# Reordering the period of the recurrent part in a one-core decoder kernel

## The edit

- The key logarithm (`ln`) goes ahead of the output's centring and variance (`cen`, `var`).
- The two exponentials on ScalarE leave `scan` and become steps of their own: the first at the end of the period, the second (with the key exponential `norm`) at the start of the next.
- `km` goes from the end of the period into the start of the next, behind level products 3.
- `bo` is split: TensorE's sums stay close to their place, VectorE's product becomes `bon`, behind `fin` and the output products `fo`, which now stand together behind the state operands.
- The first state step `ch` 0 goes from the start of a period to the end of the one before; the sample steps and the first item's exponentials are placed anew.
- The sample score sums `sisum` go from before the second value row tile to behind it.

Hunks that only rename a step in the engines' tables are left out.

```diff
@@ -120,7 +120,7 @@
 FIRST_ITEM = {12: (("derive", 0),), 22: (("place", 0), ("lmix", 0)), 23: (("lmix", 1), ("lshift", 0)),
               24: (("lshift", 1), ("ltanh", 0), ("scale", 0, 0)), 25: (("ltanh", 1), ("scale", 0, 1), ("shift", 0, 0)),
               26: (("square", 0), ("scale", 0, 2), ("shift", 0, 1)), 27: (("ss", 0), ("ln", 0), ("shift", 0, 2)),
-              28: (("norm", 0), ("gate", 0)), 29: (("scan", 0),), 30: (("km", 0), ("fin", 0, 0)),
+              28: (("norm", 0), ("gate", 0)), 29: (("scan", 0), ("exp", 0, 0), ("exp", 0, 1)), 30: (("km", 0), ("fin", 0, 0)),
               31: (("fin", 0, 1), ("fin", 0, 2))}
@@ -169,11 +169,13 @@
                 b.add(("col", slab, m, n), by[m])
         b.last_of_slab[slab] = len(b.by) - 1
-    def token_rows(slab, by, first=1, ahead=None):
+    def token_rows(slab, by, first=1, ahead=None, amid=lambda: None):
         for t in range(first if ahead is None else ahead):
             b.add(("row", slab, t), by)
         b.add(("part", slab), by)
-        for t in (first, TQ, *range(first + 1, TQ)):
+        b.add(("row", slab, first), by)
+        amid()
+        for t in (TQ, *range(first + 1, TQ)):
             b.add(("row", slab, t), by)
         b.last_of_slab[slab] = len(b.by) - 1
@@ -191,9 +193,7 @@
     for k in range(2):
         b.add(("sindex", k), "act")
     b.add(("row", SL_V, 0), "act")
-    for k in range(2):
-        b.add(("sisum", k), "dve")
-    token_rows(SL_V, "act", 1, 0)
+    token_rows(SL_V, "act", 1, 0, lambda: [b.add(("sisum", k), "dve") for k in range(2)])
     token_rows(SL_V + 1, "act")
     for s in range(SL_Q, SL_RW + 7):
         cols(s)
@@ -241,17 +241,18 @@
 RW_PERIOD = (
-    ("ch", "c", 0), ("lp", "b", 3), ("fo", "d", 0), ("fin", "a", 0), ("ch", "c", 1), ("lx", "b", 3), ("fo", "d", 1),
-    ("fin", "a", 1), ("ch", "c", 2), ("bo", "a"), ("lp", "b", 4), ("zg", "d"), ("out", "d", 3), ("out", "d", 4), ("fin", "a", 2), ("fo", "d", 2), ("scale", "p", 0), ("ch", "c", 3),
+    ("exp", "a", 1), ("norm", "a"), ("lp", "b", 3), ("km", "a"), ("ch", "c", 1), ("rstd", "d"), ("split", "t", 1), ("fin", "a", 0), ("lx", "b", 3),
+    ("ch", "c", 2), ("lp", "b", 4), ("zg", "d"), ("bo", "a"), ("fin", "a", 1), ("out", "d", 3), ("out", "d", 4), ("fin", "a", 2),
+    ("fo", "d", 0), ("fo", "d", 1), ("fo", "d", 2), ("bon", "a"), ("scale", "p", 0), ("ch", "c", 3),
     ("tl", "a", 0), ("tl", "a", 1), ("lx", "b", 4), ("shift", "p", 0), ("mxl", "d"), ("scale", "p", 1), ("ch", "c", 4), ("tl", "a", 2),
     ("tl", "a", 3), ("lp", "b", 5), ("shift", "p", 1), ("sm", "a", 0), ("ch", "c", 5), ("zshift", "z0"), ("sm", "a", 1), ("lx", "b", 5),
     ("am", "a"), ("scale", "p", 2), ("shift", "p", 2), ("gate", "p"), ("ch", "c", 6), ("wz", "b"), ("xi", "a"), ("square", "p"),
-    ("zgate", "z0"), ("bv", "a"), ("y", "c"), ("split", "s", 0), ("ch", "c", 7), ("out", "c", 0), ("lp", "a", 1), ("ss", "p"), ("zscan", "z0"), ("cen", "c"), ("out", "c", 1),
-    ("gh", "b"), ("scan", "p"), ("lx", "a", 1), ("zsquare", "z0"), ("var", "c"), ("out", "c", 2), ("km", "p"), ("zkm", "z0"), ("ry", "b"), ("lp", "a", 2),
-    ("ln", "p"), ("zln", "z0"), ("rstd", "c"), ("norm", "p"), ("znorm", "z0"), ("lx", "a", 2), ("zfin", "z0"), ("split", "s", 1))
-RW_SAMPLE = {("fin", 0): "ztl", ("fin", 1): "zsm", ("fin", 2): "zload", ("tl", 1): "za2", ("tl", 3): "zx", ("sm", 1): "zwt",
-             ("am",): "zws", ("xi",): "zy", ("bv",): "zst", ("lp", 1): "zcen", ("scan",): "zvar", ("lx", 1): "zout", ("km",): "zrstd",
-             ("lp", 2): "zfo", ("lx", 2): "zmxl"}
+    ("zgate", "z0"), ("bv", "a"), ("y", "c"), ("split", "s", 0), ("ch", "c", 7), ("out", "c", 0), ("lp", "a", 1), ("ss", "p"), ("zscan", "z0"),
+    ("ln", "p"), ("cen", "c"), ("out", "c", 1), ("lx", "a", 1), ("scan", "p"), ("gh", "b"), ("zsquare", "z0"), ("zln", "z0"), ("var", "c"),
+    ("out", "c", 2), ("lp", "a", 2), ("exp", "p", 0), ("zkm", "z0"), ("ry", "b"), ("ch", "b", 0), ("lx", "a", 2), ("zbo", "z0"), ("zexp", "z0"))
+RW_SAMPLE = {(2, "lp", 3): ("zfin",), (2, "bo"): ("ztl",), (2, "bon"): ("zsm",), (2, "fin", 2): ("zload",), (2, "tl", 1): ("za2",),
+             (2, "tl", 3): ("zx",), (2, "sm", 1): ("zwt",), (2, "am"): ("zws",), (2, "xi"): ("zy",), (2, "bv"): ("zst",), (2, "lp", 1): ("zcen",),
+             (2, "lx", 1): ("zout",), (2, "gh"): ("zvar",), (2, "exp", 0): ("zrstd",), (3, "lx", 3): ("zfo",), (3, "tl", 1): ("zmxl",)}
 def rw_order():
@@ -265,15 +266,15 @@
                 if k == 1:
                     steps.append((kind, 0))
                 continue
-            if who == "s":
-                if k == NI + 1:
+            if who in "st":
+                if k == NI + 1 + "st".index(who):
                     steps.append((kind, *x))
                 continue
-            if not 0 <= items[who] < NI or (kind == "out" and items[who] != NI - 1) or (kind == "fin" and k == 1):
+            first = k == 1 and who == "a" and kind in ("fin", "norm", "exp", "km")
+            if not 0 <= items[who] < NI or (kind == "out" and items[who] != NI - 1) or first:
                 continue
             steps.append((kind, items[who], *x))
-            if k == 2 and (kind, *x) in RW_SAMPLE:
-                steps.append((RW_SAMPLE[kind, *x], 0))
+            steps += [(name, 0) for name in RW_SAMPLE.get((k, kind, *x), ())]
     return steps
@@ -1386,11 +1387,13 @@
                     act.wait_ge(filled, plan.number(("bo", i - 1)) + 1)
                 act.activation(TM, KS, ACT.Square, scale=KKP[:, i // 2:i // 2 + 1]).then_inc(sq_ready, 1)
-            def scan(i):
-                act.wait_ge(ll_ready, i + 1)
-                ll = LL.rearrange("p (n t) -> p n t", t=C)
-                act.activation(EX[:, :, 1:C + 1], ll, ACT.Exp, scale=-DC)
-                act.activation(E2, LL, ACT.Exp, scale=DC).then_inc(exp_ready, 1)
+            def exp(i, n):
+                if n == 0:
+                    act.wait_ge(ll_ready, i + 1)
+                    ll = LL.rearrange("p (n t) -> p n t", t=C)
+                    act.activation(EX[:, :, 1:C + 1], ll, ACT.Exp, scale=-DC)
+                if n == 1:
+                    act.activation(E2, LL, ACT.Exp, scale=DC).then_inc(exp_ready, 1)
             def ln(i):
                 emptied(act, ("ss", i))
@@ -1464,18 +1467,16 @@
                 b = wait_job(act, ("zzg", 0))
                 act.activation(flat(ZGG), b[:, 0:P], ACT.Copy).then_inc(freed["act"], 1)
-            def zscan(_):
+            def zexp(_):
                 act.wait_ge(zll_ready, 1)
                 act.activation(ZE1, ZLL, ACT.Exp, scale=-DC)
                 act.activation(ZE2, ZLL, ACT.Exp, scale=DC)
-                act.activation(ZE3, ZE3, ACT.Exp, scale=-DC).then_inc(zexp_ready, 1)
+                act.activation(ZE3, ZE3, ACT.Exp, scale=-DC)
+                act.activation(ZN, ZN, ACT.Exp, scale=-0.5).then_inc(zexp_ready, 1)
             def zln(_):
                 emptied(act, ("zss", 0))
                 link(act.activation(ZN, ZN, ACT.Ln))
-
-            def znorm(_):
-                act.activation(ZN, ZN, ACT.Exp, scale=-0.5).then_inc(zn_ready, 1)
             def wsplit(n):
                 split(SL_OUT + n)
@@ -1596,7 +1597,7 @@
                 link(dve.tensor_tensor(KM, KM, KS, ALU.mult))
                 dve.scalar_tensor_tensor(TM, RS, RKP[:, c], KM, ALU.mult, ALU.mult).then_inc(rk_ready, 1)
-            def bo(i):
+            def bon(i):
                 b = wait_job(dve, ("bo", i))
                 dve.tensor_tensor(BON[:, i % 3, :], b[:, :], VS, ALU.mult).then_inc(freed["dve"], 1)
@@ -1745,11 +1746,12 @@
                 dve.tensor_tensor(ZSQ, RZ, wide(RKP), ALU.mult)
                 link(dve.tensor_tensor(ZKM, ZKM, KZ, ALU.mult))
                 dve.tensor_tensor(ZSQ, ZSQ, ZKM, ALU.mult).then_inc(zrk_ready, 1)
+
+            def zbo(_):
                 b = wait_job(dve, ("zbo", 0))
                 dve.tensor_tensor(ZBON, b[:, 0:P].rearrange("p (c t) -> p c t", t=NS), VZ, ALU.mult).then_inc(freed["dve"], 1)
             def zfin(_):
-                dve.wait_ge(zn_ready, 1)
                 dve.wait_ge(zexp_ready, 1)
                 link(dve.tensor_tensor(ZKK, ZKK, ZN, ALU.mult))
                 link(dve.tensor_tensor(ZBE, ZKK, ZA[:, 4:8], ALU.mult))
@@ -2680,9 +2682,10 @@
                 b = open_bank(pe, ("row", w, TQ))
                 mm(b[0:NS, 0:SLAB], SUM4, part, True, True).then_inc(filled, 1)
-            def token_rows(w, lo, hi, part, first=1):
+            def token_rows(w, lo, hi, part, first=1, amid=lambda: None):
                 sample_part(w, lo, hi)
                 rows(w, lo, hi, ts=(first,))
+                amid()
                 sample_sum(w, part)
                 rows(w, lo, hi, ts=range(first + 1, TQ))
@@ -2745,11 +2748,13 @@
                     last = mm(b[32 * g:32 * g + 32, 0:(PAST if k == 0 else NS)], QIB[:, g, :], rhs, True, True)
                 last.then_inc(filled, 1)
             rows(SL_V, xl, xh, ts=(0,))
-            pe.wait_ge(srl_weighted, 1)
```

(29 more changed lines are left out.)

## The computation

```python
def rwkv7_group(p, w0, w_up, a0, a_up, g_up, k_k, k_a, r_k, gn_g, gn_b, wkv0):
    ...
    w_log = -jax.nn.softplus(-(w0 + jnp.tanh(wd) @ w_up)) - 0.5
    decay = jnp.exp(-jnp.exp(w_log.astype(jnp.float32)))
    a = jax.nn.sigmoid(a0 + ad @ a_up)
    g = jax.nn.sigmoid(gd) @ g_up
    ...
    kk = heads(k * k_k)
    kk = kk * lax.rsqrt(jnp.maximum(jnp.sum(kk * kk, axis=-1, keepdims=True), 1e-24))
    k = heads(k * (1 + (a - 1) * k_a))
    r, v, a, decay = heads(r), heads(v), heads(a), heads(decay)

    def step(S, inp):
        r_t, w_t, k_t, v_t, kk_t, a_t = inp
        sa = jnp.einsum('bhij,bhj->bhi', S, -kk_t)
        S = (S * w_t[:, :, None, :] + sa[..., None] * (kk_t * a_t)[:, :, None, :]
             + v_t[..., None] * k_t[:, :, None, :])
        return S, jnp.einsum('bhij,bhj->bhi', S, r_t)
    ...
    mu = jnp.mean(y, axis=-1, keepdims=True)
    var = jnp.mean(jnp.square(y - mu), axis=-1, keepdims=True)
    yn = ((y - mu) * lax.rsqrt(var + GN_EPS)).reshape(B, T, RW_W) * gn_g + gn_b
    bonus = (jnp.sum(r * k * r_k, axis=-1, keepdims=True) * v).reshape(B, T, RW_W)
    out = (yn + bonus) * g
```

## Where the time went without the edit

| | us |
|---|---|
| median of 3 runs | 1659.16 (1650.93 to 1659.87) |
| the profiled execution's own time | 1654.71 |
| its span | 1653.0 |
| TensorE busy (PE) | 1547.9 (94%) |
| TensorE weight loads (PEld) | 1205.8 (73%) |
| VectorE busy (DVE) | 1144.9 (69%) |
| ScalarE busy (ACT) | 732.2 (44%) |
| GpSimd busy (POOL) | 270.5 (16%) |
| chain that ended last | PE 82%, DVE 8%, ACT 4%, issue 3%, SPq 2%, DMA 1% |

### Profiler output for the unedited kernel

How to read it: one execution, slowest core, us unless ns; L and a number is a source line. 1 busy time by engine, 2 the same in 40 slices (tenths; PEclk the granted TensorE clock), 3 DMA queues, 4 the chain that set the end, 5 groups by cost and what they waited for, 6 DMA issues and landing times.

```text
span 1653.0 us, 41536 instructions
## 1 busy us (share of the span) xinstructions
PE 1547.9 (94%) x17667; PEld 1205.8 (73%) x17667; DVE 1144.9 (69%) x2453; ACT 732.2 (44%) x1288; POOL 270.5 (16%) x188
## 2 busy tenths in 40 slices
PE   6999999998998797889879999999999999999998
PEld 4577666664677576667657976788888888888887
DVE  3699999988767656777732589988888886100046
ACT  5743232114678446656564125455555554322100
POOL 2332111003221111211213100000000001322100
PEclk9999999998999788988889999999999999999999
DMA  8123122225530204000104210121222222821001
GB/s 304 53 78 127 34 73 83 91 94 174 156 104 21 72 3 130 23 22 23 53 5 170 90 68 26 54 76 52 78 78 92 90 78 75 346 78 52 27 30 78
DMA packets 53874, 138.84 MB, mean 84 GB/s; under 512 B 17594, under 2 KB 24506, under 8 KB 46362
## 3 DMA queue, kind: packets, MB, share of 16 engines
q1 hardware_dynamic: 52602, 135.13, 23.9%
q0 software_dynamic: 1088, 1.05, 0.2%
HBM read 106.44 MB, written 29.72 MB: 82 GB/s over the span
## 4 chain that ended last, share of the span: by engine, by line
PE 82%; DVE 8%; ACT 4%; issue 3%; SPq 2%; DMA 1%; DVEq 0%; ACTq 0%
PE bank L2616 78%; PE bank L2780 2%; DVE arena L2279 1%; PE bank L1078 1%; PE bank L1023 1%; SPq L971 1%; DVE arena L2996 1%; DVE arena L2313 0%; DMA arena<-oht 0%; ACT L1452 0%; PE bank L1982 0%; SPq L830 0%; SPq L834 0%; DVE arena L1695 0%; DVE arena L2291 0%
## 5 line engine op out<-in xcount | busy, mean ns | idle before, releaser
L2616 PE MATMUL bank<-arena 64*64 64x64 f32 (+11 forms) x16960 | 1463.5, 281 | 93.3 <-ACT arena L1425 19.4
L2616 PEld LDWEIGHTS bank<-arena 128*128 128x128 f16 (+7 forms) x16960 | 1128.1, 123 | 427.5 <-issue 134.0
L3036 DVE TENSOR_SCALAR_CACHE_REDUCE arena<-arena 128x384 bf16<-128x384 f32 (+6 forms) x231 | 196.9, 917 | 1.2
L3165 POOL TENSOR_TENSOR arena<-arena 128x2048 f16<-128x2048 f32 x32 | 130.7, 4086 | 405.6 <-ACT arena L2823 392.5
L2822 ACT ACTIVATE arena<-arena 128x2048 f16<-128x2048 f32 x32 | 61.0, 1905 | 159.6 <-PE bank L2616 136.1
L2839 ACT ACTIVATE arena<-bank 128x352 f32<-128x352 f32 x72 | 33.1, 462 | 184.3 <-PE bank L2616 184.3
L1829 POOL TENSOR_TENSOR arena<-arena 128x512 f32<-128x512 f32 x40 | 55.1, 1385 | 259.6 <-PE bank L2616 129.6
L2473 POOL COPY arena<-arena 128x2 f32<-128x2 f32 x22 | 22.5, 1021 | 426.5 <-DVE arena L2413 326.7
L2444 DVE COPY arena<-bank 128x256 f32<-128x256 f32 x4 | 1.7, 424 | 121.5 <-PE bank L2616 121.5
L2136 ACT ACTIVATE arena<-arena 128x1024 f16<-128x1024 f32 x76 | 65.9, 938 | 35.7 <-DVEq L2304 35.7
L2191 ACT ACTIVATE arena<-bank 128x264 f32<-128x264 f32 x114 | 43.4, 389 | 79.3 <-PE bank L2616 79.3
(11 more groups left out here) (292 smaller groups left out, 1457.5 us busy)
## 6 DMA issues: line engine op xcount, KB each, us to landing
arena<-slabs SPq DMA_DIRECT2D x53, 1024.0 KB, 4.8
arena<-kcache SPq DMA_DIRECT2D x32, 256.0 KB, 2.9
arena<-vcache SPq DMA_DIRECT2D x32, 256.0 KB, 3.0
prw<-arena SPq DMA_DIRECT2D x42, 176.0 KB, 1.9
hd<-arena SPq DMA_DIRECT2D x11, 528.0 KB, 2.8
arena<-xt SPq DMA_DIRECT2D x8, 528.0 KB, 11.1
x1d<-arena SPq DMA_DIRECT2D x8, 512.0 KB, 2.6
arena<-x1d SPq DMA_DIRECT2D x1, 4096.0 KB, 19.3
```

Source lines behind the costliest of these rows:

```text
L2616: return nc.tensor.matmul(out, lhsT, rhs, start=start, stop=stop, skip_group_check=True)
L3036: last = dve.tensor_scalar(junk, a, s, None, op, ALU.add, accum_out=cnt[:, k:k + 1])
L3165: pool.tensor_tensor(WL[r].rearrange("p a b -> p (a b)"), STG[s], WH[r].rearrange("p a b -> p (a b)"), ALU.subtract).then_inc(slab_lo, 1)
```

## Measured

Run time went down by 1.1%.

| | before | after |
|---|---|---|
| median, same chip, us | 1655.1 (1650.93 to 1659.87, 4 runs) | 1633.76 (1629.49 to 1636.94, 4 runs) |
| ratio after to before | | 0.9892, 95% interval 0.987 to 0.9914 |
| span of the profiled execution, us | 1653.0 | 1631.9 |
| TensorE busy, us | 1547.9 | 1535.6 |
| ScalarE instructions | 1288 | 1286 |

The kernel became faster by 21.3 us by the medians, 17.9 us by the ratio (0.0108 times 1655.1). Timed again later, beside 13 runs of the kernel before (median 1652.43), the changed kernel took 1631.4 us: ratio 0.9877, interval 0.9844 to 0.9911. The span fell by 21.1 us. The two ScalarE instructions that are gone are table loads (28 before, 26 after). The fall of TensorE's busy time by 12.3 us belongs to this pair of traces: in second traces of the same two kernels it is 1538.1 (span 1644.0) and 1535.8 us (span 1628.8).

The account below looks back on a forecast made before the run. The prediction took TensorE to bound the kernel. It summed 1.6 us a period, 12 us over eight items, and 3 us for the sample score sums to 15 us off 1659.16, forecasting 1644 us, between 1630 and 1656.

Parts of the forecast that it names:

- The sum: Whole kernel: 1.6 us a period, 12 us over eight items, plus 3 us for sample sums: 15 us off 1659.16.
- the chain of waits: Between two periods: ScalarE's table loads, logarithms and copy, then VectorE's output product and state step, delay TensorE's state update.
- TensorE bounds the kernel, with 3.8 us of idle time a period: Steady recurrent part: TensorE busy 106.78 of 120 us, idle about 13.2 us in some 3.5 periods of 34 us.
- the clock of 0.90: Steady recurrent part: granted TensorE clock, stated as 0.90, with no gain put on it.
- 1.28 us a period for the table load taken out of the chain: Between two periods: moving the key logarithm ahead of the variance takes one table load out, winning 1.28 us a period.
- The pair of exponentials is split, so that ScalarE no longer stops for the scan (18.2 us).: Recurrent part: splitting the exponentials ends ScalarE's 18.2 us wait for VectorE's scan, 2.3 us an item; no separate gain.
- About 1.5 us a period for the output products behind the state step, less 1.2 us given back.: Between periods: moving two output products wins about 1.5 us; about 1.2 us is given back before later level updates.
- The give-back: Each period: products and key operations must still precede later level updates, costing about 1.2 us.
- 3 us for the sample score sums: Sample score sums: moving them saves 3 of the 4.4 us TensorE waited for their weighting.
- The strongest way to the other side, VectorE becoming the wait: Before level 4 update: bonus and output products block; 3 us a period given back, lower clock, about 1663 us; no own chance.

## Looking back

### Why the prediction was right in its time and wrong in its reasons

The prediction was 1644 us (1630 to 1656), 15 us faster. Measured were 1633.76 us, 17.9 to 21.3 us faster. The direction held and the size came out 3 to 6 us above the forecast. The sum behind them did not hold.

**The main cause of the gain is the new order of steps at the end of a period, which the prediction never named.** The recurrent part works through 8 items (pairs of heads times halves of the tokens), one period each. With that order alone put into the kernel before, and two steps of the 32 sample tokens moved to fit it, the kernel took 1639.13 us beside 1651.27 us, 12 us of some 20. Before the change TensorE did the level 2 products of the triangular solve and then at once the level 2 update, which needs ScalarE's copies of these products; it stood still for 1.8 to 2.7 us in each of four steady periods. The new order puts the read operands of an older item (`ry`), and its first state step, between the two. In that place the pause fell to 0.66 us or less.

How the 12 us come about inside this order is shown only in part. A wait of 1.6 to 2.1 us for the level 3 copies appeared behind the place that was mended, so that in the four periods the waits for level copies fell only from 10.8 to 8.7 us. Over the seven periods between the first and the last item TensorE's idle time fell by 6 to 8 us, nearly 5 us of it at two waits by the sample steps with a new one of 1.5 us against them, and its busy time for the same matmuls by 5 us, with less of them at half clock.

The prediction read the chain of waits, which in that place runs through ScalarE's table loads and logarithms, and took these for the cost; it did not ask what TensorE had left to do meanwhile. The diff showed it: `ry` ahead of level products 2 in the old list, behind them in the new one.

**Step by step.**

- *TensorE bounds the kernel, with 3.8 us of idle time a period.* True, and idle time was half of the gain. From item 0 to item 7 it fell by 7 to 8 us (42.5 to 35.9 us and, in second traces, 40.1 to 32.2 us). TensorE's busy time for the same matmuls fell by 6 to 8 us (230.6 to 222.2 and 231.2 to 224.8 us), for which the prediction had no term: it gave the clock of 0.90 and put nothing on it in its sum. In the last four of these seven periods most of the gain is busy time: 124.24 to 118.78 us, with 33.5 us at half clock before and 21.2 and 15.9 us in two traces after, and idle time fell from 15.4 to 13.8 us only. Whole executions point the same way: seven of the kernel before with a granted clock of 0.966 to 0.970 over the span took 1645.7 to 1648.7 us, three of the changed kernel with 0.967 to 0.970 took 1630.5 to 1636.9 us, so that at the same clock some 12 of the 20 us are left.
- *1.28 us a period for the table load taken out of the chain* (10 us over eight items). This is the term that failed. With the key logarithm back behind the variance's, all else as changed, the kernel took 1631.81 us at a ratio of 0.9876, against 0.9877 for the changed kernel: worth nothing that the runs can tell. In these runs a load of 1.28 us in the chain of waits cost nothing, with TensorE's other work in that place.
- *The pair of exponentials is split, so that ScalarE no longer stops for the scan (18.2 us).* The wait is gone, but with ScalarE's whole order back the kernel lost only 2 to 5 us (ratio 0.9905 against 0.9892 and 0.9877). The prediction named it and put no figure of its own on it.
- *About 1.5 us a period for the output products behind the state step, less 1.2 us given back.* The direction was right: with VectorE's whole order back (output products, bonus and key operations, which were not tried apart) the kernel took 1638.88 us, 5 to 10 us slower by medians and ratios, 0.6 to 1.2 us for each of eight items. Net of what is given back, the prediction had left 0.3 us of this term. The give-back is seen: TensorE's wait for VectorE's level updates rose from 4.0 to 15.0 us.
- *3 us for the sample score sums* (moved one row tile later). The wait fell from 4.4 to 0.9 us, and the half clock from 86 to 90 us behind it is gone. With the sums back the kernel took 1637.77 us, 2 to 4 us more by the ratios, inside their intervals.
- *The sum.* 1.6 us a period over eight items is 12.8 us, which the prediction carried as 12.
- *The strongest way to the other side, VectorE becoming the wait.* It does wait more often on VectorE, but in shorter pieces (longest 1.4 us in the four periods, where the level copies had 2.6 us), and the clock rose.

So 12 us were forecast for the recurrent part and 14 to 15 came between items 0 and 7. An order that stood in no term gave 12 us when it was run alone, while the term for the table load, 10 us over eight items, was worth nothing. That the total fell close to the measured one is chance as far as these two go.

**What the clock adds to a pause.** One period of the trace before, in windows (columns as in every window row: length, busy time of TensorE, its weight loads, VectorE, ScalarE, GpSimd, then the granted clock):

```profile
762.00:764.00 2.00, 1.62 (x71) 1.31 (x63) 1.93 (x5) 1.97 (x4) 0.89 (x1) 1.00 0.04 8
764.00:766.00 2.00, 0.00 (x0) 0.00 (x0) 0.41 (x2) 2.00 (x6) 0.87 (x1) 1.00 0.00 0
766.00:768.00 2.00, 1.37 (x48) 1.22 (x52) 0.68 (x3) 1.97 (x4) 0.00 (x0) 0.68 0.03 8
768.00:770.00 2.00, 2.00 (x40) 1.55 (x32) 1.31 (x2) 1.82 (x5) 1.08 (x1) 0.50 0.00 0
...
776.00:778.00 2.00, 2.00 (x10) 1.03 (x9) 0.79 (x2) 0.84 (x2) 0.00 (x0) 0.76 0.03 8
...
778.00:798.00 20.00, 20.00 (x622) 16.32 (x623) 15.66 (x31) 13.72 (x32) 4.22 (x3) 1.00 0.02 4
```

TensorE does nothing from 764 to 766 (the whole pause is 2.65 us in its timeline, again for the level copies), then the clock is 0.50, the lower of its two levels (1.2 instead of 2.4 GHz), until some 777, and 1.00 again through 20 us of unbroken work. Some 10 us at half speed follow one pause of 2.65 us here. The length of a pause does not set what follows it, though. Behind the pause of 2.57 us that ends at 732.37 in the same trace, only some 3 us are at half clock (first fence), and in the changed kernel some 10 us are, behind pauses of 1.51 and 0.57 us between 749 and 751.5 (second fence):

```profile
732.00:734.00 2.00, 1.28 (x40) 1.12 (x40) 0.60 (x3) 1.98 (x3) 0.00 (x0) 0.64 0.00 0
734.00:736.00 2.00, 2.00 (x36) 1.60 (x36) 1.29 (x3) 1.77 (x5) 0.79 (x1) 0.50 0.00 0
736.00:738.00 2.00, 1.07 (x37) 0.78 (x36) 1.97 (x4) 0.60 (x1) 0.57 (x1) 1.00 0.00 0
```
```profile
750.00:752.00 2.00, 0.86 (x26) 0.72 (x29) 1.03 (x4) 1.09 (x3) 0.00 (x0) 0.82 0.03 8
752.00:760.00 8.00, 7.16 (x107) 5.21 (x100) 7.14 (x15) 3.03 (x7) 1.77 (x1) 0.50 0.01 2
760.00:762.00 2.00, 2.00 (x8) 0.51 (x7) 1.34 (x3) 0.80 (x2) 0.00 (x0) 0.62 0.00 0
```

In the last of the changed kernel's four periods the idle time comes in pieces instead:

```profile
784.00:786.00 2.00, 1.42 (x67) 1.21 (x67) 1.59 (x5) 2.00 (x6) 0.00 (x0) 1.00 0.03 8
786.00:788.00 2.00, 1.44 (x40) 1.02 (x39) 1.97 (x3) 1.64 (x5) 1.43 (x1) 1.00 0.00 0
788.00:790.00 2.00, 0.33 (x4) 0.19 (x4) 1.97 (x7) 0.00 (x0) 0.00 (x0) 1.00 0.03 8
790.00:792.00 2.00, 1.96 (x38) 1.44 (x39) 1.97 (x4) 1.17 (x3) 0.00 (x0) 1.00 0.00 0
```

Idle time is 2.85 us from 784 to 792, the longest piece 1.45 us in the timeline, and the clock stays at 1.00. It doesn't stay so in all of its periods: in the others of these four it falls to 0.50 for some 3 to 10 us. The Trainium skill, "TensorE: Matmul & The Clock Gate", section "Part 1: The HAM clock gate", says that "the default state is throttled, and activity releases the throttle"; these rows agree, with 0.50 after the pause and 1.00 once TensorE had been busy. That the clock's share of the gain was caused by the shorter pauses is argued from the totals of the four periods, 33.5 and 33.6 us at half clock in two traces before against 21.2 and 15.9 us after; the single pauses above do not bear it out one by one, and no run held the pauses and changed the clock alone.

### What to carry to other kernels

When the chain of waits runs through another engine's instructions, look first at what the waiting engine could do in that time: a new order with independent work of its own between the product and the step that needs its copy took 12 us off here (not all of it at that pause), and taking the table load out of the chain took nothing off. Look where the pause goes: here much of it came back one level later. Compare two traces over the same work (between the same instructions), not over the same microseconds, and split the difference into idle and busy time, over every stretch that changed: four steady periods alone made the gain look like clock (5.4 of 7.0 us), seven periods showed half of it as idle time. Where busy time falls for the same matmuls, look at the granted clock. A sum whose total comes out right is not thereby explained: put the terms back one at a time, and then run what is left alone.

### What the runs showed that was not expected

- The same four steady periods (items 3 to 7), step for step, took 130.3 to 135.4 us in four executions of three kernels, with 10.4 to 24.4 us of them at half clock. Single traces differ by that much in 130 us while the whole executions of the changed kernel lie within 7 or 8 us in 1633 (those of the kernel before within 14.5 us).
- The first item's transposes, which stand ahead of the reordered periods, began between 529.0 and 542.0 us in the eleven traces. The four with the sums in the old place are at 536.1, 536.3, 539.5 and 542.0 us, the seven with the sums moved at 529.0 to 536.7 us: the medians (537.9 and 533.4 us) differ by 4.5 us, about what the sums' wait and half clock come to, within a scatter of 6 to 8 us.
- ScalarE's table load took 1283 ns in each of the eight loads in front of the variance's logarithm, and the activation behind it started 0.01 us after its end (762.60 + 1.28, then 763.89), the load itself 0.02 us after the activation ahead of it (728.07 + 0.61, then 728.70). The Trainium skill, "ScalarE: Activation LUTs", section "What ACT_TABLE_LOAD costs", has the same 1283 ns and adds about 1380 ns of drain for each switch. The first figure agrees; no such drain is in this trace, and the measurement decides.
